# Gathering the first expert's 64 rows inside the mixing stage of a hybrid decoder step

## The chip, the cores and the metric

The kernel runs on one core of a Trainium2 chip. The metric is the device time of one execution in microseconds (us); the time of a kernel is the median of its runs. TensorE (PE), VectorE (DVE), ScalarE (ACT), GpSimd (POOL) and SyncE (SP) each follow an instruction stream of their own and meet through semaphores. SyncE, ScalarE and GpSimd also issue transfers, which all run on the same 16 DMA engines.

## The reference

One step of a decoder layer over 2048 prompt rows and 32 sample rows of width 1024: a combined input projection, a sparse attention and a state space scan, an output projection with a residual, and a hierarchical mixture of experts. What matters here is the end:

```python
h = h + jnp.concatenate([attn_out, ssd_out], axis=-1) @ w_out
h = h + hier_moe(rmsnorm(h, norm2_w), ...)
# hier_moe: a group of 4 by argmax, 2 of its 8 experts, their gates; for the rows of each expert:
hdn = jax.nn.silu(xb @ w_gate[e]) * (xb @ w_up[e])
yr = hdn @ w_down[e]
```

There are 32 experts with a hidden width of 512, so 6 MB of weights each. Each of the 2080 rows goes to two experts, and how many rows an expert gets depends on the data.

## The kernel before, in words

`trunk_step` runs nine stages one after the other. Each has its own tiles and semaphores, and a barrier of all engines ends it (L175 in `Alloc.__exit__`). The change concerns the mixing stage `mix_out` (L2627), the expert stage `experts` (L3059) and what is allocated around both (L3495).

**The mixing stage** walks over 17 tiles of up to 128 rows: output projection, residual, norm, router. The normed rows `xn` are stored to a scratch tensor `xn2` in DRAM and read back turned. For each tile TensorE also adds to a map of slots: each expert has 64 leading slots (LEAD), in two units of 32 (UPE = 2, BR = 32), and `pm` sums in PSUM which token sits in which of the 32 x 64 leading slots. The step for a tile is `unit_map` (L2975), two products of one-hot tiles that VectorE makes in `first_units` (L2862); each raises the semaphore `near_ok`. `near_ok` begins at 2, so it stands at NT + 2 = 19 when the map is complete. The last call is `unit_map(TILES)` on L3032, right after the total of the expert counts (L3031, `tot_ok`).

Behind the tiles VectorE does one long sequence by itself (L2927 to L2965). It reads the counts (L2929), works out how many further blocks of 32 rows each expert needs, their prefix sum (`blocks`, L2940), and from it a slot for each token (L2944 to L2950). Then it makes 34 one-hot tiles (L2958), from which TensorE builds the map of the later blocks in 34 products (L3036). While TensorE finishes, VectorE waits for `near_ok` and writes the first 64 columns of the row table `keep["rows"]` in four instructions, one per quarter row (L2959 to L2961). When the later map is done (`map_ok`) it writes the other 186 columns (L2964), and the stage ends. GpSimd has only the 17 small powers for the norm to do (L2766 to L2770) and is through long before.

**The expert stage** goes through the experts in order. For each, GpSimd gathers the 64 leading rows by the row table in two indirect transfers (`gather_first`, L3125 to L3127; 128 quarter rows each, tile `xgF`), VectorE transposes them (L3206), and TensorE makes the gate and up products (L3236). Then come activation (L3175), product (L3218), transposes (L3245) and down products (L3255). Rows beyond 64 come in small blocks of 32, at least two per expert (LEAST): the first is gathered by L3136 into `xg1`, further ones by L3145 into `xgS`, each behind a copy of its indices (L3134, L3143) and a drain of GpSimd. ScalarE stores the results to `yslot`; its copy of a small block's result (L3164) waits for the store of the block before.

The first thing that GpSimd does in the stage is `gather_first(0)` (L3129), and the first thing that VectorE does is to wait for it. SyncE issues the weight loads: those of expert 0 already in the mixing stage (L2759 to L2762), those of expert 1 and the gate and up weights of expert 2 at once after the barrier (L3106 to L3108), all later ones when TensorE has passed the expert whose buffer they take (`began`, `hF_t`).

## Time and profile before

| what | value |
|---|---|
| time, median of 3 runs | 3209.07 us (3208.27 to 3209.87) |
| the profiled execution | 3210.93 us |
| its span | 3208.7 us |
| TensorE busy | 2626.1 us, 82% |
| VectorE busy | 1603.4 us, 50% |
| ScalarE busy | 1120.9 us, 35% |
| GpSimd busy | 748.5 us, 23% |
| mean granted TensorE clock | 0.91 |
| mean DMA rate | 145 GB/s |
| mixing stage | from 1898 to 2244 us |
| expert stage | from 2244 to 3125 us |

The busy shares are means over nine stages with different limits, so they say little about a change at one seam. The profile divides the span into 40 slices of 80 us; this seam lies at the start of slice 29, the first of ten in which TensorE and the DMA engines are both busy. Below, PEld is TensorE's weight load, which overlaps its matmuls; SPq, ACTq and so on are an engine's queue of instructions that do no arithmetic; "idle before" tells how long the engine had done nothing and what ended that. Times from issue to landing belong to transfers. A record of fp32 matmuls is half of one product, so 34 products show as 68.

### The profile page before, as it was taken

How to read it: one execution, taken by the hardware profiler on the slowest of the kernel's cores; microseconds unless marked ns; L12 is line 12 of the kernel's file. 1: busy time of each engine (PE TensorE's matmuls, PEld its weight loads, DVE VectorE, ACT ScalarE, POOL GpSimd, SP SyncE). 2: the span in 40 equal slices, each digit the busy share in tenths (PEclk: the TensorE clock that was granted, in tenths of full speed). 3: DMA queues.
4: the chain of work that ended last, by engine and by line, in shares of the span. 5: the costliest groups of instructions: out<-in, count | busy, mean ns of one | idle time of the engine just before them, and what ended most of it. 6: DMA issues, size and time to landing. Idle time of an engine off the chain costs nothing. (4 is left out here: it accounts for less than half of the span.)

```text
span 3208.7 us, 53411 instructions
## 1 busy us (share of the span) xinstructions
PE 2626.1 (82%) x19445; PEld 1376.1 (43%) x19445; DVE 1603.4 (50%) x3920; ACT 1120.9 (35%) x2199; POOL 748.5 (23%) x897
## 2 busy tenths in 40 slices
PE   7998996885965656777897779996899999999980
PEld 3444443342642334555565544543444444444440
DVE  1147477686976689888884424566111111111107
ACT  1123263465644579875564310110111111111112
POOL 1313122031340333323333400000211112111115
PEclk9999998997977779888998889997999999999995
DMA  6010101011441323100004846541877767777738
GB/s 218 20 61 21 69 13 43 29 36 45 135 133 49 110 85 122 54 27 14 15 14 160 254 131 202 178 142 46 332 299 299 297 244 289 297 301 279 262 125 339
DMA packets 246940, 464.43 MB, mean 145 GB/s; under 512 B 38782, under 2 KB 105584, under 8 KB 246720
## 3 DMA queue, kind: packets, MB, share of 16 engines
q1 hardware_dynamic: 202028, 346.51, 30.2%
q0 software_dynamic: 26960, 86.99, 8.4%
q10 hardware_dynamic: 17732, 28.05, 2.4%
q8 instruction: 132, 2.16, 0.3%
q14 instruction: 88, 0.72, 0.1%
HBM read 365.98 MB, written 95.48 MB: 144 GB/s over the span
## 5 line engine op out<-in xcount | busy, mean ns | idle before, releaser
L792 PE MATMUL pj_cm<-pj_xT,pj_w 128*64 128x512 f32 (+1 forms) x1216 | 398.1, 603 | 8.0 <-ACT pj_xst L690 5.4
L792 PEld LDWEIGHTS pj_cm<-pj_xT,pj_w 128*64 128x64 f32 (+1 forms) x1216 | 154.0, 164 | 244.5 <-issue 231.8
L3210 DVE TENSOR_TENSOR ex_hidS<-ex_sgS,ex_pguS 128x128 f32<-128x128 f32 x85 | 24.5, 288 | 465.7 <-ACT ex_sgS L3154 465.7
L2029 ACT ACTIVATE ap_PT<-ap_TB 128x512 f32<-128x512 f32 (+3 forms) x320 | 154.5, 530 | 151.2 <-PE ap_TB L2293 150.3
L2281 PE MATMUL ap_SB<-keep_kT,ap_qs 64*128 64x512 f32 (+3 forms) x640 | 164.5, 620 | 51.4 <-DVE ap_m L2207 42.7
L2293 PE MATMUL ap_TB<-keep_const,ap_L 128*128 128x128 f32 x1088 | 167.0, 295 | 45.2 <-ACT ap_PT L2029 42.3
L2304 PE MATMUL ap_OB<-ap_PT,keep_V 128*64 128x128 f32 x2176 | 156.7, 306 | 46.1 <-ACT ap_PT L2029 46.1
L2293 PEld LDWEIGHTS ap_TB<-keep_const,ap_L 128*128 128x128 f32 x1088 | 123.8, 148 | 150.4 <-issue 64.9
L716 ACT ACTIVATE se_U<-se_sc,se_cand 128x512 bf16<-128x512 f32 (+4 forms) x141 | 162.1, 1151 | 62.9 <-DVEq L537 62.7
L516 DVE TENSOR_SCALAR_CACHE_REDUCE se_U<-se_sc,se_cand 128x384 bf16<-128x384 f32 (+7 forms) x162 | 165.0, 1050 | 12.9 <-issue 0.4
L2039 ACT ACTIVATE ap_L<-ap_L,ap_nm 128x128 f32<-128x128 f32 (+15 forms) x128 | 153.0, 1198 | 36.7 <-DVE ap_nm L2212 32.5
L2304 PEld LDWEIGHTS ap_OB<-ap_PT,keep_V 128*64 128x64 f32 x2176 | 139.0, 155 | 55.4 <-ACT ap_PT L2029 43.6
L2090 DVE TENSOR_SCALAR_CACHE_REDUCE ap_marks<-ap_sc,ap_cand 128x1664 bf16<-128x1664 f32 (+1 forms) x72 | 145.8, 2032 | 5.5
L3164 ACT ACTIVATE ex_yS<-ex_pyS 128x256 f32<-128x256 f32 x85 | 32.6, 383 | 286.0 <-DMA yslot<-ex_yS 251.4
L3218 DVE TENSOR_TENSOR ex_hidF<-ex_sgF,ex_pguF 128x256 f32<-128x256 f32 x32 | 13.5, 421 | 233.3 <-ACT ex_sgF L3175 233.3
L3016 PE MATMUL mo_po<-pre_wo,out_ost 128*128 128x512 f32 x256 | 121.4, 618 | 8.6 <-DMA out_ost<-attT 8.6
L2013 ACT ACTIVATE ap_marks<-ap_sc,ap_cand 128x1920 bf16<-128x1920 f32 (+1 forms) x62 | 120.7, 1947 | 9.0 <-DVEq L2100 9.0
L3016 PE MATMUL mo_po<-pre_wo,mo_catT 128*128 128x512 f32 (+1 forms) x272 | 122.3, 592 | 0.0
L3262 PE MATMUL ex_pguS<-ex_wgu,ex_xTS 128*32 128x256 f32 x1984 | 113.5, 381 | 2.0 <-DVE ex_xTS L3224 2.0
L819 PE MATMUL pj_zp<-pj_w,pj_xT 128*128 128x512 f32 x256 | 114.4, 600 | 0.0
L3143 POOL COPY ex_cur<-pre_rows 128x1 int32 x53 | 9.6, 182 | 431.6 <-DVE ex_xTS L3224 255.3
L423 POOL COPY pj_halo<-pj_xst 128x3 f32<-128x3 f32 x12 | 2.5, 206 | 452.6 <-ACT pj_xst L690 452.6
(621 smaller groups left out, 5060.3 us busy)
## 6 DMA issues: line engine op xcount, KB each, us to landing
pre_down_wd<-in_w_down SPq DMA_DIRECT2D x16, 2048.0 KB, 14.7
ex_wd<-in_w_down SPq DMA_DIRECT2D x16, 2048.0 KB, 14.8
pre_down_wgu<-in_w_gate SPq DMA_DIRECT2D x11, 2048.0 KB, 9.9
pre_down_wgu<-in_w_up SPq DMA_DIRECT2D x11, 2048.0 KB, 16.9
ex_wgu<-in_w_gate SPq DMA_DIRECT2D x11, 2048.0 KB, 9.7
ex_wgu<-in_w_up SPq DMA_DIRECT2D x11, 2048.0 KB, 14.8
pre_wo<-in_w_gate SPq DMA_DIRECT2D x10, 2048.0 KB, 10.2
pre_wo<-in_w_up SPq DMA_DIRECT2D x10, 2048.0 KB, 16.1
```

Of the source, the lines that this page charges most:

```text
L516: v.tensor_scalar(hits[s][:, 0:keys(h, s)], row_of(h, s), cand[:, s:s + 1].bitcast(F32), None, op, ALU.add, accum_out=cnt[:, s:s + 1])
L716: act_e.activation(hits[s][:, 0:keys(h, s)], row_of(h, s), ACT.Sign, bias=cand[:, s:s + 1].bitcast(F32), scale=-1.0, accum_out=cnt[:, s:s ...
L792: mm = pe.matmul(cm[u % 2][cols * n:cols * n + cols, 0:width_], w[:, k, c0:c0 + cols], xT[:, k, 0:width_], start=(k == 0), stop=(k == KD - 1))
L819: mm = pe.matmul(zp[s % 2][0:parts, :], xT[:, k, s * P:s * P + parts], w[:, k, WZ0:WX0], start=(k == 0), stop=(k == KD - 1))
L2013: s_.activation(hits[i][:, 0:keys(i)], row_of(i), ACT.Sign, bias=cand[:, i:i + 1].bitcast(F32), scale=-1.0, accum_out=cnt[:, i:i + 1])
L2029: s_.activation(PT[:, e, o:o + w], TB[t % 2][:, 0:w], ACT.Copy).then_inc(pt_ok, 1)
L2039: s_.activation(L[:, u % 2, e, 0:n], L[:, u % 2, e, 0:n], ACT.Exp, bias=nm[:, h:h + 1], accum_out=rs[:, j % 2, h:h + 1]).then_inc(exp_ok, 1)
L2090: v.tensor_scalar(hits[s][:, 0:keys(s)], row_of(s), cand[:, s:s + 1].bitcast(F32), None, op, ALU.add, accum_out=cnt[:, s:s + 1])
L2281: pe.matmul(SB[:, 2 * (use % 2) + e, 0:w], qs[hs, j % 2, c, :], keep["kT"][hs, o:o + w], start=True, stop=True).then_inc(s_ok, 1)
L2293: mm = pe.transpose(TB[t % 2][:, at:at + P], L[:, u % 2, e, o + at:o + at + P], ident)
L2304: mm = pe.matmul(OB[HD * e:HD * e + HD, P * c:P * c + P], keep["V"][:, kb, HD * e:HD * e + HD], PT[:, e, P * kb:P * kb + P], start=(kb == ...
L3016: mm = pe.matmul(po[par][n][r, :], att, wo[:, k, 512 * n:512 * n + 512], start=(k == 0), stop=(k == KD - 1))
```

## The change

The four instructions that write the first 64 columns of the row table move up in VectorE's sequence, with their wait for `near_ok`: from behind the 34 one-hot tiles to right behind the counts, ahead of the drain and the shift on L2931. The last of them raises a new semaphore, `lead_ok`. GpSimd waits for it behind its last power and then issues the two gathers of expert 0, still inside the mixing stage. The tile `xgF` and its semaphore are therefore allocated around both stages. The gather itself becomes a function of its own, `gather_lead`, which the expert stage goes on using for experts 1 to 31; its call for expert 0 is gone there. Nothing that is computed changes.

```diff
--- before.py
+++ after.py
@@ -2678,7 +2678,7 @@
         po = [[a.ps(f"po{m}{n}") for n in range(2)] for m in range(2)]
         pl, pr = a.ps("pl"), a.ps("pr")
         names = ("w_in", "n_in", "io_in", "cd_t", "cd_ok", "ct_ok", "o_ok", "h_ok", "sq_ok", "ms_ok", "pow_ok", "xn_ok", "xt_ok", "cd_in", "l_ok", "l_cp", "ngm_ok",
-                 "gx_ok", "d_ok", "ex_ok", "a_ok", "r_ok", "r_cp", "tot_ok", "oh_ok", "map_ok", "one_ok", "near_ok", "go")
+                 "gx_ok", "d_ok", "ex_ok", "a_ok", "r_ok", "r_cp", "tot_ok", "oh_ok", "map_ok", "one_ok", "near_ok", "lead_ok", "go")
         sm = {n: a.sem(n) for n in names}
         c_in, s_in, x_in, q_in, st = ([a.sem(f"{n}{i}") for i in range(2)] for n in ("c_in", "s_in", "x_in", "q_in", "st"))
         free = a.sem("free")
@@ -2768,6 +2768,8 @@
                 pool.tensor_tensor(rstd[:], ms[:], keep["half"][:, 0:1], ALU.pow).then_inc(sm["pow_ok"], 1)
             pool.wait_ge(sm["ms_ok"], NT)
             pool.tensor_tensor(rstd[0:DEC, :], ms[0:DEC, :], keep["half"][0:DEC, 0:1], ALU.pow).then_inc(sm["pow_ok"], 1)
+            pool.wait_ge(sm["lead_ok"], 1)
+            gather_lead(pool, io, keep, 0)
 
         @block.scalar
         def _(s):
@@ -2927,6 +2929,10 @@
             v.tensor_scalar(later[:], rank[:].rearrange("p t k -> p (t k)"), float(LEAD), None, ALU.is_ge)
             v.wait_ge(sm["tot_ok"], 1)
             v.tensor_scalar(cnti[:], pr[:, 64:64 + NEXP], float(BR - 1 - LEAD), None, ALU.add)
+            v.wait_ge(sm["near_ok"], NT + 2)
+            for q in range(4):
+                ins = v.tensor_scalar(keep["rows"][32 * q:32 * q + 32, 0:UNITS], pm[0:BR, 0:UNITS], 4.0, float(q), ALU.mult, ALU.add)
+            ins.then_inc(sm["lead_ok"], 1)
             v.drain()
             v.tensor_scalar(cnti[:], cnti[:], SHIFT, None, ALU.arith_shift_right)
             v.drain()
@@ -2956,9 +2962,6 @@
             for i in range(2 * NT):
                 r = slice(0, rows_of(i // 2))
                 v.tensor_scalar(oneblk[r, i, :], iota[r, 0:MAXS], blkf[r, i:i + 1], keep["tok"][r, i // 2:i // 2 + 1], ALU.is_equal, ALU.mult).then_inc(sm["oh_ok"], 1)
-            v.wait_ge(sm["near_ok"], NT + 2)
-            for q in range(4):
-                v.tensor_scalar(keep["rows"][32 * q:32 * q + 32, 0:UNITS], pm[0:BR, 0:UNITS], 4.0, float(q), ALU.mult, ALU.add)
             v.wait_ge(sm["map_ok"], 1)
             for q in range(4):
                 v.tensor_scalar(keep["rows"][32 * q:32 * q + 32, UNITS:UNITS + MAXS], pl[0:BR, 0:MAXS], 4.0, float(q), ALU.mult, ALU.add)
@@ -3056,6 +3059,15 @@
     return keep["V"][:].rearrange("p t d -> p (t d)")[:, 0:D]
 
 
+def quarter_rows(io):
+    return io["xn2"].rearrange("r (q c) -> (r q) c", q=4)
+
+
+def gather_lead(pool, io, keep, e):
+    for u in range(UPE):
+        pool.indirect_dma_start(keep["xgF"][:, u, :], None, quarter_rows(io), bass.IndirectOffsetOnAxis(ap=keep["rows"][:, UPE * e + u:UPE * e + u + 1], axis=0)).then_inc(keep["xgF_in"], 16)
+
+
 def experts(nc, io, keep):
 
 
@@ -3067,20 +3079,20 @@
         wd = [keep["ew_d"], a.sb("wd", [P, DE // P, D])]
         rows = keep["rows"]
         cur = [a.sb(f"cur{n}", [P, 1], I32) for n in range(2)]
-        xgF, xg1, xgS = a.sb("xgF", [P, UPE, D // 4]), a.sb("xg1", [P, D // 4]), a.sb("xgS", [P, D // 4])
+        xgF, xg1, xgS = keep["xgF"], a.sb("xg1", [P, D // 4]), a.sb("xgS", [P, D // 4])
         xTF, xTS = a.sb("xTF", [P, KD, UPE, BR]), a.sb("xTS", [P, KD, BR])
         sgF, hidF = a.sb("sgF", [P, DE // 2]), a.sb("hidF", [P, DE // 2])
         sgS, hidS = a.sb("sgS", [P, DE // 4]), a.sb("hidS", [P, DE // 4])
         hTF, hTS = a.sb("hTF", [P, 2, 2, LEAD]), a.sb("hTS", [P, 4, BR])
         yF, yS = a.sb("yF", [P, D // 2]), a.sb("yS", [P, D // 4])
         pguF, phF, pyF, pguS, phS, pyS = (a.ps(n) for n in ("pguF", "phF", "pyF", "pguS", "phS", "pyS"))
-        names = ("xgF_in", "xF_ok", "began", "guF_ok", "sgF_ok", "hidF_ok", "hF_t", "hF_ok", "yF_ok", "yF_cp", "yF_st",
+        names = ("xF_ok", "began", "guF_ok", "sgF_ok", "hidF_ok", "hF_t", "hF_ok", "yF_ok", "yF_cp", "yF_st",
                  "xgS_in", "xS_ok", "guS_ok", "sgS_ok", "hidS_ok", "hS_t", "hS_ok", "yS_ok", "yS_cp", "yS_st", "go")
         sm = {n: a.sem(n) for n in names}
         gu_in = [keep["ew_gu_in"], a.sem("gu_in1"), a.sem("gu_in2")]
         d_in = [keep["ew_d_in"], a.sem("d_in")]
         block = a.block()
-        quarters = io["xn2"].rearrange("r (q c) -> (r q) c", q=4)
+        quarters = quarter_rows(io)
 
         def first_small(eng, e):
 
@@ -3122,11 +3134,6 @@
 
         @block.gpsimd
         def _(pool):
-            def gather_first(e):
-                for u in range(UPE):
-                    pool.indirect_dma_start(xgF[:, u, :], None, quarters, bass.IndirectOffsetOnAxis(ap=rows[:, UPE * e + u:UPE * e + u + 1], axis=0)).then_inc(sm["xgF_in"], 16)
-
-            gather_first(0)
             for e in range(NEXP):
                 lo = first_small(pool, e)
                 if e:
@@ -3137,7 +3144,7 @@
                 if e + 1 < NEXP:
                     if e == 0:
                         pool.wait_ge(sm["xF_ok"], 1)
-                    gather_first(e + 1)
+                    gather_lead(pool, io, keep, e + 1)
                 with more_small(pool, e, lo) as b:
                     pool.wait_ge(sm["xS_ok"], b)
                     pool.tensor_copy(cur[1][:], rows[:, ds(b + UNITS, 1)])
@@ -3202,7 +3209,7 @@
         @block.vector
         def _(v):
             def turn_first(e):
-                v.wait_ge(sm["xgF_in"], 16 * UPE * (e + 1))
+                v.wait_ge(keep["xgF_in"], 16 * UPE * (e + 1))
                 v.transpose(xTF[:].rearrange("p k h t -> p h k t"), xgF[:].rearrange("p h (k t) -> p h k t", t=32)).then_inc(sm["xF_ok"], 1)
 
             def hidden_small(b):
@@ -3494,6 +3501,7 @@
                     attend_sample(nc, io, keep)
                 with Alloc(nc, "pre_down") as d:
                     keep["hx"] = d.sb("hx", [P, 2, D])
+                    keep["xgF"], keep["xgF_in"] = d.sb("xgF", [P, UPE, D // 4]), d.sem("xgF_in")
                     keep["ew_gu"], keep["ew_d"] = d.sb("wgu", [P, KD, 2, DE]), d.sb("wd", [P, DE // P, D])
                     for name in names[len(early):]:
                         if name != "attend_sample":
```

## Rows read from the trace of the kernel before

**Rows 1.** Busy time by stretches: us, each engine's busy time, granted clock, DMA share, GB/s.

```profile
2253.00:2262.00 9.00, 8.67 (x32) 2.73 (x31) 0.45 (x1) 0.27 (x1) 3.09 (x5) 0.81 1.04 417
...
2800.00:3000.00 200.00, 194.28 (x2296) 89.81 (x2286) 22.11 (x55) 25.80 (x82) 37.81 (x56) 1.00 0.77 289
```

**Rows 2.** Timeline, end of the mixing stage: start us, us, engine, line, what, idle before.

```profile
2223.02 0.60 PE L2980 MATMUL mo_pm<-mo_oneunit,mo_oneof 32*32 32x64 f32 x4 [1.47 <-DVE mo_oneunit L2881]
2223.13 0.18 DVE L2931 TENSOR_SCALAR mo_cnti<-mo_cnti 128x32 int32<-128x32 int32 x1
...
2228.36 9.82 DVE L2958 TENSOR_SCALAR pre_wo<-mo_iota,mo_blkf,keep_const 128x186 f32<-128x186 f32 x34
...
2228.79 12.85 PE L3036 MATMUL mo_pl<-pre_wo,mo_onerow 128*32 128x186 f32 x68 [5.17 <-DVE pre_wo L2958]
...
2238.11 0.89 DVE L2961 TENSOR_SCALAR pre_rows<-mo_pm 32x64 int32<-32x64 f32 x4
...
2241.68 1.41 DVE L2964 TENSOR_SCALAR pre_rows<-mo_pl 32x186 int32<-32x186 f32 x4 [2.68 <-PE mo_pl L3036]
```

**Rows 3.** Instructions of the barrier's line (L175) between mixing and expert stage.

```profile
L175 DVEq EVENT_SEMAPHORE  x1: 21/21/21, 2244.0 to 2244.0; - x1
```

**Rows 4.** Timeline, start of the expert stage.

```profile
2244.76 1.01 POOL L3127 DMA_INDIRECT ex_xgF<-xn,pre_rows  x1 [46.63 <-POOLq L175]
...
2246.07 0.95 POOL L3127 DMA_INDIRECT ex_xgF<-xn,pre_rows  x1 [0.30 <-issue]
...
2251.97 0.71 DVE L3206 STREAM_TRANSPOSE ex_xTF<-ex_xgF 128x512 f32<-128x512 f32 x1 [8.88 <-DMA ex_xgF<-xn,pre_rows]
2252.34 8.10 SPq L198 DMA_DIRECT2D pre_wo<-in_w_up  x1
2252.79 0.98 POOL L3136 DMA_INDIRECT ex_xg<-xn,ex_cur  x1 [5.57 <-issue]
...
2252.83 8.84 PE L3236 MATMUL ex_pguF<-pre_down_wgu,ex_xTF 128*64 128x512 f32 x32 [11.19 <-DVE ex_xTF L3206]
...
2258.94 0.45 DVE L3216 STREAM_TRANSPOSE ex_xTS<-ex_xg 128x256 f32<-128x256 f32 x1 [6.26 <-DMA ex_xg<-xn,ex_cur]
...
2261.75 0.97 POOL L3145 DMA_INDIRECT ex_xgS<-xn,ex_cur  x1 [2.02 <-issue]
...
2262.99 3.66 PE L3262 MATMUL ex_pguS<-pre_down_wgu,ex_xTS 128*32 128x256 f32 x64
...
2268.73 0.45 DVE L3224 STREAM_TRANSPOSE ex_xTS<-ex_xgS 128x256 f32<-128x256 f32 x1 [1.34 <-DMA ex_xgS<-xn,ex_cur]
...
2270.43 3.66 PE L3262 MATMUL ex_pguS<-pre_down_wgu,ex_xTS 128*32 128x256 f32 x64
...
2298.45 7.09 PE L3236 MATMUL ex_pguF<-pre_wo,ex_xTF 128*64 128x512 f32 x32
```

**Rows 5.** Products of the late slot map (L3036), busy time by stretches, PEclk granted.

```profile
2230.00:2232.00 2.00, 2.00 (x8) 1.16 (x7) 0.50 0.00 0
...
2234.00:2236.00 2.00, 2.00 (x15) 1.37 (x14) 1.00 0.00 0
```

**Rows 6.** Last stage, VectorE's additions (L3374) and GpSimd's gathers (L3334): ns minimum/median/maximum.

```profile
L3374 DVE SCALAR_TENSOR_TENSOR keep_kT<-co_ya,keep_gate,keep_kT x2: 1284/1317/1350, 3132.5 to 3136.2; 128x1024 f32<-128x1024 f32 x2
...
L3334 POOL DMA_INDIRECT co_yb<-yslot,keep_slot x17: 866/948/2020, 3127.3 to 3186.1; - x17
```

**Rows 7.** The barrier ahead of the mixing stage, and VectorE's first instruction behind it.

```profile
L175 DVEq EVENT_SEMAPHORE  x1: 21/21/21, 1898.2 to 1898.2; - x1
...
1898.36 0.17 DVE L2797 MEMSET mo_ones<- 128x128 f32 x1 [5.10 <-PEq L175]
```

**Rows 8.** DMA issues from 2240 to 2260 us: KB, us from issue to landing.

```profile
pre_wo<-in_w_up SPq DMA_DIRECT2D x1, 2048.0 KB, 24.2
```

**Rows 9.** Waits from 2240 to 3100 us: total us, times, longest us.

```profile
ACT ex_yS L3164 <- DMA yslot<-ex_yS: 248.1, 62, 7.9
...
PE ex_pyF L3255 <- issue: 22.2, 15, 3.3
```

## The prediction

> **What bounds the kernel now.** I read four views, from wide to narrow. First the busy time of each engine by stretches. In the expert stage TensorE is the bound: of the 200 us from 2800 to 3000 it is busy for 194.28 us, at a granted clock of 1.00 [rows 1]. So whatever moves the first matmul of that stage should move its end, unless a transfer or a store sits on the path. Second the timeline of the last 20 us of the mixing stage: VectorE and TensorE hand one chain to each other, from the total of the expert counts to the last write of the row table [rows 2]. Third the barrier between the stages, which VectorE passes at 2244.0 [rows 3]. Fourth the timeline of the first 27 us of the expert stage [rows 4]. There the reader is to see a hole: the barrier opens at 2244.0, but the first matmul starts at 2252.83, after 11.19 us of idle TensorE. In the hole stand two gathers on GpSimd (2244.76 and 2246.07), their flight until VectorE can start at 2251.97, one transpose of 0.71 us and a hand-over. This change is about that hole. It cannot be worth more than the 8.83 us between barrier and first matmul plus what the idle time costs TensorE in clock.
>
> **What the change adds ahead of the barrier.** VectorE now waits, after the counts, for the near half of the slot map, and writes 64 columns of the row table in four instructions. The matmuls that finish this map start at 2223.02 and take 0.60 us, so the wait ends at 2223.62; the four writes take 0.89 us [rows 2]. The next instruction of the chain, the shift of the counts, started at 2223.13 and can now start at 2224.6, with some 0.1 us of drain: 1.5 us later. Behind it on VectorE is the whole computation of slots and blocks, and behind that TensorE's 34 products that build the late half of the map. In the old place the four writes cost nothing: VectorE then waited 2.68 us for the last of those products [rows 2], so taking them away there gives nothing back. The wait just grows to 3.6 us. The sum of this part is a barrier at 2245.5 instead of 2244.0.
>
> This 1.5 us has a margin, since TensorE is the slower of the two in those products. It made 8 matmul records in 2.00 us while the granted clock was 0.50 (1.2 GHz), and 15 in 2.00 us at 1.00 (2.4 GHz) [rows 5]. The engine was at the lower level from the start at 2228.79 until between 2232 and 2234. At the higher level it keeps pace with VectorE (0.289 us per one-hot table, 9.82 over 34 [rows 2]) and cannot catch up. At the lower level a product takes 0.50 us, so each microsecond there costs 1 - 0.289 / 0.50 = 0.42 us. A slow stretch half as long or half as long again, some 2 us, moves the end by 0.8 us either way. I take 1.5 us, with 0.7 and 2.3 as ends.
>
> **The two gathers in their new place.** GpSimd has been idle for 46.63 us when it issues them now [rows 4]. In the new place it issues them from about 2224.6 to 2227.1 (0.95 us each and 0.30 between). From the second issue to VectorE's start was 5.90 us before [rows 4], so the rows lie in SBUF near 2232, some 13 us ahead of the barrier. Their flight is hidden by the slot arithmetic and the products. If that cover were gone, the wait at the start of the next stage would be back, up to the same 5.9 us. Nothing is queued behind them on GpSimd in this stage, and SyncE's and ScalarE's queues are not passed.
>
> Beside them VectorE runs the two long instructions of the slot arithmetic. In the last stage two VectorE instructions with two tiles of 1024 columns as input took 1284 and 1350 ns with gathers running beside them. It was the gathers that stretched there, from 948 ns in the median up to 2020 ns [rows 6]. So I cost VectorE nothing (the difference of its two would be 0.07 us), and GpSimd up to 2 us, which its 13 us of margin hide.
> The Trainium skill has a rule here that speaks against the change (SBUF — State Buffer, Who interferes with whom): a VectorE instruction with two SBUF inputs and a GpSimd instruction that reads SBUF share a port pair, and the one that comes second stands still until the first is done. By it VectorE could be the one held, and the gain would be the 4.7 us of the rival below, which is priced from rows; by the rows above it is 6.6 us. The trace so far shows GpSimd held.
>
> **The start of the expert stage.** After the barrier VectorE's transpose has its data. A VectorE whose first instruction waits for nothing started 0.2 us after the barrier of the mixing stage (1898.2 to 1898.36) [rows 7]. So the transpose runs from 2245.7 to 2246.4, and TensorE follows 0.15 us behind, as it does now (2252.68 to 2252.83): first matmul at 2246.55, 6.3 us earlier. The weights of expert 0 are no obstacle: they were loaded in the middle of the mixing stage.
>
> The 32 matmuls took 8.84 us, where a later expert's took 7.09 us [rows 4]; the granted clock of the stretch 2253 to 2262 was 0.81 [rows 1]. TensorE came out of 11.19 us of idle time. It will now come out of 3.4 us (2243.15 to 2246.55), after products at the higher clock. Between 7.1 us (clock kept) and 8.84 us (clock as before) I take 8.3 us. It is nearer the slow end, since 3.4 us is just longer than the longest pause that down products make in the loop, 3.3 us [rows 9], where the clock stays near 1.00 [rows 1]. So the gate and up product ends at 2254.85. From its end to the first matmul of the small block (2261.67 to 2262.99) lay 1.32 us of activation, product and transposes. The small block thus starts at 2256.2 instead of 2262.99, 6.8 us earlier. With the two ends it is 2255.0 or 2256.7, so 8.0 or 6.3 us.
>
> **What is late next.** Two other gathers are still issued behind the barrier. The first small block's rows go out at 2252.79 and are ready for VectorE at 2258.94, 6.15 us later [rows 4]. GpSimd sat idle for 5.57 us ahead of it, from the copy of the indices on; it drains there, and the first expert's gathers were still flying. Now nothing flies. The first gather stood 0.76 us behind the barrier; for a copy, a drain and the issue I put 1.4 to 1.9 us there, an estimate between that row and twice it with the 0.30 us between two gathers. So the issue is at 2246.9 to 2247.4 and the rows are there by 2253.5, transposed by 2254.0. They are needed at 2256.2: hidden, by 2 us. The second small block's rows were issued 8.96 us after the first's (2252.79 to 2261.75) and ready 6.98 us later at 2268.73; the transpose of 0.45 us ended 1.25 us before their matmuls began at 2270.43 [rows 4]. Now the issue is at about 2256.1, the rows ready at 2263.1 and turned at 2263.5; TensorE wants them at 2256.2 + 7.44 = 2263.6. The margin is gone, and with the ends above TensorE waits 0 to 1.1 us. I take 0.2 us. This is what caps the gain: a faster first product would only wait here.
>
> Of the weights, the last of the three loads that start at the barrier was issued at 2252.34 [rows 4] and landed 24.2 us later [rows 8], at 2276.5; with the barrier it comes 1.5 us later, 2278. Expert 2 needs it at 2298.45 [rows 4], in future near 2291.9. It stays hidden by 14 us.
>
> **The sum.** Earlier start of the small block 6.8 us, less 0.2 us of wait, is 6.6 us; the 1.5 us ahead of the barrier are already in it. The profiled execution took 3210.93 us, its span 3208.7; a like one would take 3204.3. The median of the runs is 1.9 us lower, 3209.07, so the prediction is 3202.5 us. That is 0.206% and stands almost on the line of 0.2% (6.4 us, 3202.65), about what a measurement of this kernel can tell from no change.
>
> **Rivals.**
> *Given back in the expert loop.* The first experts run 6.6 us earlier, their weight loads at the barrier 1.5 us later, on DMA engines that are full (share 1.04, 417 GB/s from 2253 to 2262 [rows 1]). ScalarE's copy of a small block's result waits for the store of the one before it: 248.1 us in 62 waits, the longest 7.9; TensorE pays for some of them, 22.2 us in 15 waits, at most 3.3 each [rows 9]. If the stores of experts 1 and 2 meet more of the burst, one wait of 3.3 us more leaves a gain of 3.3 us (3205.8), two leave none (3209.1). For it speaks the full DMA, against it that each store and each later load follows the matmuls and moves with them. Chance 0.2.
> *VectorE held by the gathers.* Two holds of 0.95 us, one per gather, on the slot chain: the barrier moves by 3.4 us, the gain is 4.7 us, 3204.4. Rows 6 speak against it. Chance 0.08.
> *The hole is not where I see it.* Something else that the gathers hide, such as TensorE's or VectorE's own start in the new block, needs the same 8 us. Then only the 1.5 us are left: 3210.6. Against it speaks the start within 0.2 us [rows 7]. Chance 0.05.
> *Slower.* The same chain of stores decides, but in a lasting way: every expert's copy meets the weight load of a later expert, because the loads start at a slightly different point of the stores. With four new waits of 3.3 us or more the loss is 13.2 against 6.6 us of gain: 3215.7. Against it speaks that loads and stores both follow TensorE, so their distance stays once the first burst is through. Chance 0.05.
>
> **How the numbers follow.** The forecast itself has 0.62. Its ends are a gain of 7.9 us (the second small block's rows at the early end, 7.1, and a barrier 0.8 us earlier) and 5.5 us (a product of 8.84 us, 6.3, and a barrier 0.8 us later). Waits in the later loop that fall differently I put at one microsecond to either side, less than a third of the longest. The range 3199.8 to 3207.0 holds these, the held VectorE and half of the give-back: a little over 8 in 10. Of the 0.62 I put 0.48 beyond 0.2%, for the point lies just past the line but a few waits that fall otherwise can add as well; with 0.02 from the give-back that is 0.50 faster. Slower is the last rival, 0.05; the rest is 0.45.
>
> **What would show it.** Right: the four row writes stand at about 2223.7, the shift of the counts 1.5 us later than now; gathers at 2224.6; the barrier 1.5 us later; the transpose 0.2 us and the first matmul about 1 us behind the barrier; the first small block's gather about 1.5 to 2 us behind it; TensorE's total wait in the expert loop unchanged. Wrong: a gap ahead of the second small block of more than 1.1 us, slot arithmetic that takes longer than now, a first product at 1.2 GHz throughout with the barrier more than 2.3 us late, or new waits of ScalarE's copies for stores in experts 1 to 4.

## The result, and the profile after

The changed kernel takes 3215.62 us (median of 20 runs), the kernel before 3208.97 us in the same session: a ratio of 1.0017, interval 1.0011 to 1.0024. By the medians it is **slower by 6.6 us** (3.5 to 7.7 by the interval), where I forecast it faster by 6.6. The profiled execution took 3214.89 us, its span 3213.1 us.

First the place that I looked at most: the timeline of the changed kernel at the end of the mixing stage and the start of the expert stage (start us, us, engine, line, what, idle before). Lines answer to [rows 2] and [rows 4].

```profile
2220.32 0.90 DVE L2934 TENSOR_SCALAR pre_rows<-mo_pm 32x64 int32<-32x64 f32 x4 [0.60 <-PE mo_pm L2983]
2221.31 0.18 DVE L2937 TENSOR_SCALAR mo_cnti<-mo_cnti 128x32 int32<-128x32 int32 x1
2221.50 1.01 POOL L3068 DMA_INDIRECT pre_down_xgF<-xn,pre_rows  x1 [26.72 <-DVE pre_rows L2934]
...
2222.82 0.95 POOL L3068 DMA_INDIRECT pre_down_xgF<-xn,pre_rows  x1 [0.30 <-issue]
2222.83 1.30 DVE L2950 TENSOR_TENSOR mo_big<-mo_o,mo_base 128x1088 f32<-128x1088 f32 x1
2224.21 1.28 DVE L2952 TENSOR_REDUCE mo_slotf<-mo_big 128x34 f32<-128x1088 f32 x1
...
2226.64 9.82 DVE L2964 TENSOR_SCALAR pre_wo<-mo_iota,mo_blkf,keep_const 128x186 f32<-128x186 f32 x34
...
2227.07 13.49 PE L3039 MATMUL mo_pl<-pre_wo,mo_onerow 128*32 128x186 f32 x68 [6.78 <-DVE pre_wo L2964]
...
2240.59 1.41 DVE L2967 TENSOR_SCALAR pre_rows<-mo_pl 32x186 int32<-32x186 f32 x4 [4.13 <-PE mo_pl L3039]
...
2243.08 0.71 DVE L3213 STREAM_TRANSPOSE ex_xTF<-pre_down_xgF 128x512 f32<-128x512 f32 x1 [1.08 <-PEq L175]
...
2244.09 9.59 PE L3243 MATMUL ex_pguF<-pre_down_wgu,ex_xTF 128*64 128x512 f32 x32 [3.53 <-DVE ex_xTF L3213]
...
2254.99 3.66 PE L3269 MATMUL ex_pguS<-pre_down_wgu,ex_xTS 128*32 128x256 f32 x64
...
2261.51 0.45 DVE L3231 STREAM_TRANSPOSE ex_xTS<-ex_xgS 128x256 f32<-128x256 f32 x1 [2.11 <-DMA ex_xgS<-xn,ex_cur]
```

The reader sees that the change does what it says. The row writes stand early, the gathers follow, and VectorE's long instruction beside the second gather takes 1.30 us. TensorE starts 1.07 us behind the first weight load (issued at 2243.02) instead of 8.75 us (2252.83 less 2244.08). The hole is gone, and so is the gain.

Second, the timeline of the changed kernel around the two stores of small results that ScalarE's copies in experts 1 and 2 wait for (ACTq: ScalarE's DMA issues, SPq: SyncE's; `ex_yF` is an expert's result for its 64 leading rows, 256 KB, `ex_yS` that of a small block, 128 KB):

```profile
2262.93 1.20 ACTq L3196 DMA_DIRECT2D yslot<-ex_yF  x1
...
2268.64 1.09 ACTq L3177 DMA_DIRECT2D yslot<-ex_yS  x1
2269.10 0.37 SPq L198 DMA_DIRECT2D pre_down_wgu<-in_w_gate  x1
2269.51 5.66 SPq L198 DMA_DIRECT2D pre_down_wgu<-in_w_up  x1
...
2282.81 0.38 ACT L3171 ACTIVATE ex_yS<-ex_pyS 128x256 f32<-128x256 f32 x1 [7.27 <-DMA yslot<-ex_yS]
...
2283.57 5.19 PE L3262 MATMUL ex_pyF<-ex_wd,ex_hTF 128*64 128x512 f32 x16 [2.66 <-issue]
...
2295.14 1.06 ACTq L3177 DMA_DIRECT2D yslot<-ex_yS  x1
...
2310.75 0.38 ACT L3171 ACTIVATE ex_yS<-ex_pyS 128x256 f32<-128x256 f32 x1 [8.69 <-DMA yslot<-ex_yS]
...
2311.51 6.57 PE L3262 MATMUL ex_pyF<-pre_down_wd,ex_hTF 128*64 128x512 f32 x16 [4.08 <-issue]
```

The same steps in the timeline of the kernel before:

```profile
2270.94 1.20 ACTq L3189 DMA_DIRECT2D yslot<-ex_yF  x1
...
2276.64 1.09 ACTq L3170 DMA_DIRECT2D yslot<-ex_yS  x1
2277.26 0.37 SPq L198 DMA_DIRECT2D pre_down_wgu<-in_w_gate  x1
...
2285.36 0.38 ACT L3164 ACTIVATE ex_yS<-ex_pyS 128x256 f32<-128x256 f32 x1 [1.66 <-PE ex_pyS L3276]
...
2289.03 3.65 PE L3255 MATMUL ex_pyF<-ex_wd,ex_hTF 128*64 128x512 f32 x16
...
2310.51 0.39 ACT L3164 ACTIVATE ex_yS<-ex_pyS 128x256 f32<-128x256 f32 x1 [4.52 <-DMA yslot<-ex_yS]
...
2311.29 3.65 PE L3255 MATMUL ex_pyF<-pre_down_wd,ex_hTF 128*64 128x512 f32 x16
```

Before, the store of 2276.64 is off by the time that ScalarE wants its tile again, and the copy waits for TensorE alone. After, the store of 2268.64 holds the copy until 2282.81, 14.2 us after its issue; the copy waits 7.27 us for it. ScalarE runs in order, so the copy of the activations (the next instruction) is late as well, and TensorE stands 2.66 us for it. Then it pays a second time: its down product takes 5.19 us instead of 3.65. Together 4.2 us, which is all that expert 1 got longer (its period from first product to the next expert's grew from 22.27 to 26.52 us). Expert 2 pays 4.08 us of wait and 2.92 us of slow product; its period grew from 28.26 to 34.90.

Why the store is late stands in the windows: busy time per stretch, and at the end granted clock, DMA share, GB/s. First the changed kernel, then the kernel before.

```profile
2270.00:2275.00 5.00, 5.00 (x24) 1.44 (x20) 0.00 (x0) 0.00 (x0) 0.98 (x1) 1.00 1.05 408
2275.00:2280.00 5.00, 5.00 (x88) 2.85 (x90) 1.04 (x2) 0.38 (x1) 1.53 (x3) 1.00 1.05 408
2280.00:2285.00 5.00, 2.34 (x24) 0.85 (x14) 0.15 (x1) 0.94 (x3) 1.52 (x2) 0.83 1.07 406
...
2310.00:2315.00 5.00, 3.49 (x10) 1.17 (x12) 0.73 (x2) 0.94 (x3) 0.18 (x1) 0.56 0.85 338
```

```profile
2275.00:2280.00 5.00, 4.89 (x35) 1.99 (x29) 0.45 (x1) 0.55 (x2) 1.15 (x2) 1.00 0.45 118
2280.00:2285.00 5.00, 5.00 (x48) 1.97 (x44) 1.04 (x2) 0.38 (x1) 0.05 (x1) 1.00 1.03 396
```

Before, the store comes out when the burst of three weight loads, which starts at the barrier, is just through: from 2275 to 2280 the DMA engines are less than half busy. After, the experts start 7.7 us earlier against the same burst, the store comes out inside it, the next load is put right behind, and the engines are full in one stretch. The granted clock says where the slow products come from: its mean is 0.83 and 0.56 of 2.4 GHz in the stretches from 2280 to 2285 and from 2310 to 2315, in which a wait ends and the product behind it begins at 1.2 GHz (0.50 from 2284 to 2286).

Expert 2's store (2295.14) comes when the burst itself is over: the last of its three loads was issued at 2251.40 and landed 27.6 us later, at 2279.0. What queued up behind the burst is not over. The down weights of expert 2 are issued earlier than before (2277.35 against 2285.53, or 34.3 us behind the first weight load against 41.5), but they take longer to land, as the issues from 2270 to 2290 us show (KB each, us to landing; first the changed kernel, then the kernel before):

```profile
pre_down_wd<-in_w_down SPq DMA_DIRECT2D x1, 2048.0 KB, 22.5
```

```profile
pre_down_wd<-in_w_down SPq DMA_DIRECT2D x1, 2048.0 KB, 15.4
```

So in both kernels they land 56.8 us behind the first weight load: up to here the loads as a whole have not moved with the experts. The copy of expert 2 goes on at 2310.75, against 2310.51 before. By then the whole lead is used up, and the slow product comes on top.

The books of the two profiled executions: mixing stage from barrier to barrier 348.7 us against 345.8 (+2.9); barrier to first matmul -7.7; experts 0 to 8, from the first product of expert 0 to that of expert 9, 244.12 against 233.33 (+10.8); experts 9 to 30 605.5 against 602.7 (+2.8); the end -0.4. Stages ahead of the mixing stage happened to end 3.9 us earlier. The sum is +4.4 us to rounding, as the spans have it (3213.1 and 3208.7); without that 3.9 it is 8.3, beside 6.6 by the medians.

One more thing shows in the barrier's line. First the changed kernel, then the kernel before:

```profile
L175 SPq DRAIN  x12: 7/7/11, 759.3 to 3212.0; - x12
```

```profile
L175 SPq DRAIN  x11: 7/7/11, 759.7 to 3208.0; - x11
```

There is a twelfth barrier. The block that now holds the gathered rows (`pre_down`) had no semaphore before; with the new one its exit clears semaphores and passes a barrier of its own. I had not seen that.

### The profile page after: what moved, and what is told of

Read it like the earlier page. It is cut to its first block and busy times, and to the rows that moved or that the text cites. A ratio compares the mean times of both kernels' runs of the same rounds, so it can differ in the third digit from the quotient of the medians.

```text
span 3213.1 us, 53424 instructions
## 1 busy us (share of the span) xinstructions
PE 2629.3 (82%) x19445; PEld 1369.3 (43%) x19445; DVE 1603.0 (50%) x3920; ACT 1120.6 (35%) x2199; POOL 747.6 (23%) x897
## 5 line engine op out<-in xcount | busy, mean ns | idle before, releaser
L792 PEld LDWEIGHTS pj_cm<-pj_xT,pj_w 128*64 128x64 f32 (+1 forms) x1216 | 153.8, 164 | 244.2 <-issue 231.6
## 6 DMA issues: line engine op xcount, KB each, us to landing
ex_wd<-in_w_down SPq DMA_DIRECT2D x16, 2048.0 KB, 15.6
ex_wgu<-in_w_up SPq DMA_DIRECT2D x11, 2048.0 KB, 15.6
```

Of the source, the lines that this page charges most:

```text
L792: mm = pe.matmul(cm[u % 2][cols * n:cols * n + cols, 0:width_], w[:, k, c0:c0 + cols], xT[:, k, 0:width_], start=(k == 0), stop=(k == KD - 1))
```

## The experiments

**Theory (backlog).** The burst of loads at the barrier does not move with TensorE, so an earlier start puts the first stores into it; each late store costs TensorE a wait and then a slow product. **Rivals:** the chain ahead of the barrier or the extra barrier costs the time; or **phase**, any shift of loads against stores redraws the waits, with no order.

**1. The row writes alone, in the kernel before.**

```diff
  v.tensor_scalar(cnti[:], pr[:, 64:64 + NEXP], ...)
+ v.wait_ge(sm["near_ok"], NT + 2)
+ for q in range(4):
+     v.tensor_scalar(keep["rows"][32 * q:32 * q + 32, 0:UNITS], pm[0:BR, 0:UNITS], ...)
```

The same lines go from their old place; the gathers stay in the expert stage.

> Of the change only the four row writes move up, with their wait; the gathers stay behind the barrier. If the cost sits in the longer chain of the mixing stage (rival 1), this kernel is as slow as the whole change, some 6 us above the kernel before. If the stores of the expert stage take the gain back (theory), it costs 1.5 to 2.9 us alone, and the expert stage is as long as before, about 881 us from barrier to barrier.

Measured: 1.0007, 0.9997 to 1.0017 (3212.27 us against 3208.57). The mixing stage takes 349.0 us as in the changed kernel; expert 1 takes 22.26 us and expert 2 27.90 us. The chain costs 2 to 3 us and brings none of the waits.

**2. The change without the twelfth barrier.**

```diff
- keep["xgF"], keep["xgF_in"] = d.sb("xgF", ...), d.sem("xgF_in")
+ keep["xgF"] = d.sb("xgF", ...)        # semaphore from the block outside
```

> The whole change, with the new semaphore allocated one level further out, where semaphores are cleared anyway. The trace of the change counts one barrier more than before (12 against 11), at its very end. If that barrier were the loss (rival 2), this kernel is level with before or faster, 3203 to 3209 us. By the theory it is worth only the time of one clear and one barrier, 0.5 to 1.2 us, and some 5 us remain.

Measured: 1.0020, 1.0012 to 1.0029. Eleven barriers, and no time won that can be told: the barrier is not where the loss is. Experts 1 and 2 take 26.68 and 34.87 us, so the pattern of the changed kernel comes back in another execution.

**3. The start held back.**

```diff
+ v.wait_ge(sm["xgS_in"], 16)           # rows of the first small block
  turn_first(0)
```

> The whole change, but VectorE's first transpose also waits for the rows of the first small block, so TensorE starts about 7 us later, as late behind the barrier as before. If an earlier start is a gain that other costs outweigh (rivals 1 and 2, the clock), holding it makes the kernel slower still, by some 6 us, to 3221. By the theory, in which the early experts run into the weight loads of the barrier and their stores wait, holding brings the old phase back: the loss of experts 1 and 2 goes (4.25 and 6.64 us in the trace of the change), and the kernel is no slower than the change, 3211 to 3215 us.

Measured: 1.0002, 0.9994 to 1.0011 (3210.06 us). The change without the twelfth barrier, measured beside it, took 3214.85: this kernel is 4.8 us *faster* by the medians, with a start 7.3 us later (8.41 us behind the first load). From the timeline of this kernel:

```profile
2275.55 1.09 ACTq L3177 DMA_DIRECT2D yslot<-ex_yS  x1
...
2284.09 0.38 ACT L3171 ACTIVATE ex_yS<-ex_pyS 128x256 f32<-128x256 f32 x1 [1.63 <-PE ex_pyS L3284]
```

Chain, extra barrier and early gathers are all still in it; only the early start is gone, and the copy waits for TensorE again. That the early start itself makes the loss is shown.

**4. A second result tile**, so that a copy need not wait for the store right ahead of it, in the kernel before and in the changed one.

```diff
- yS = a.sb("yS", [P, D // 4])
+ yS, yL = a.sb("yS", ...), a.sb("yL", ...)   # yS: an expert's first copy, yL: those in its block loop
```

> The kernel before with the second result tile, as the control for the changed kernel with two tiles (3207.9 us). If the waits of the static copies for stores are all that took the gain back, the change is worth its 6 us between these two kernels, and this one stands near 3214 us. If stores that follow each other inside one expert take over as the wait (the trace of the changed kernel with two tiles has such waits of up to 14.4 us), this one stands level, 3204 to 3210 us.

> The whole change, and the last small block of an expert is copied to a tile of its own with its own semaphore, so that ScalarE's copy at the start of the next expert no longer waits for the store of the block before. By the theory the waits ahead of the down products go (26.3 us in 14 waits in the trace of the change, 22.2 in 15 before) and with them what the change gave back: 15 to 30 us faster than the change, so 3186 to 3200 us. If stores have nothing to do with it, the time stays at 3215 us.

Measured: in the kernel before 0.9974, 0.9963 to 0.9986 (3201.83 us), in the changed one 1.0002, 0.9993 to 1.0011 (3207.88 us). Neither is what I expected: the changed kernel gained some 7 us instead of 15 to 30, and the kernel before gained too, and more, so that with two tiles the change costs some 8 us, each measured against the kernel before beside it. Expert 1 of the changed kernel is down to 22.26 us and experts 0 to 8 to 236.2 (234.1 in the kernel before with two tiles). Its waits show what took over:

```profile
ACT ex_yL L3172 <- DMA yslot<-ex_yL: 115.8, 17, 14.4
...
PE ex_pyS L3287 <- ACT ex_hTS L3166: 26.9, 6, 6.4
```

In an expert of three or more blocks two copies still share the second tile. The changed kernel also lost 10.8 us in experts 9 to 30 (610.4 against 599.6), which the burst does not explain; that part, and with it most of what the change costs with two tiles, stays open. The second tile without the change is the fastest kernel of this study, ahead of both.

**5. All later gate and up loads put later**, from the expert's first matmul to its first transposes, in both kernels; and the same with two tiles and no extra barrier.

```diff
- sp.wait_ge(sm["began"], e - 1)
+ sp.wait_ge(sm["hF_t"], e - 1)
```

> The kernel before, with the gate and up weights of an expert asked for at the transposes of the expert two ahead (some 8 us later) instead of at its first matmul, so that the store issued with that first matmul has the DMA engines for itself. By the theory most of the 22.2 us of waits ahead of the down products go: 10 to 22 us faster than before. If weight loads don't hold the stores up, the time stays at 3209 us; if loads then come too late, TensorE waits for weights and it is slower.

> The changed kernel with the same later weight loads. By the theory the first experts no longer meet load 3 on the way of their store, so the change gains here what it was forecast to gain: this kernel is 4 to 7 us faster than the kernel before with later loads. If the loss has another cause, it is slower than that one by some 6 us, as without the later loads.

> The changed kernel with later loads, the second result tile and without the extra barrier. If both remedies act on different waits (copies at the start of an expert, copies inside one), it is the fastest of all, 3180 to 3195 us. If one covers the other, it is level with the changed kernel with later loads alone.

Measured: 1.0246 (1.0228 to 1.0264), 1.0231 (1.0207 to 1.0255) and 1.0220 (1.0201 to 1.0240). A miss: the gate and up weights of one expert and the down weights of the one ahead of it, 6 MB, now start at the same moment, and the kernels lose 73 to 81 us. The third is level with the second, one of the two outcomes expected for it. With this order the changed kernel lies 7.6 us below the kernel before by the medians, but the intervals overlap, so I lean on it for nothing.

**6. Only the load that the first store meets held back**: SyncE issues expert 3's weights when that store has landed.

```diff
+ if e == 3:
+     sp.wait_ge(sm["yS_st"], 32)
```

> The kernel after, but SyncE issues the gate and up weights of expert 3 only once the store that stands right before them (the small block's result, 2268.64 in the trace of the changed kernel) has landed; nothing else differs. Theory (this one load, 0.4 us behind the store on DMA engines that are still full with the burst of the barrier, is what the change collides with): the store lands by about 2277, when the first three loads are through, ScalarE's copy in expert 1 waits for TensorE and no longer 7.27 us for the store, the period of expert 1 falls from 26.5 to 22.3 us and that of expert 2 from 34.9 to about 28.3; some of the 10.8 us may be given back in expert 3 (22.3 against 26.3 before), so 5 to 10 us faster than the change: a ratio to the kernel before of 0.9985 to 1.0005. Rival (the loss belongs to the experts running closer together, whichever load stands where): expert 1 is freed but the wait moves to expert 2 or 3, the sum of the periods stays at 848 to 851, the ratio at 1.0013 to 1.0022.

> The same hold of expert 3's gate and up weights in the kernel before. There the store is issued at 2276.64, when the first three loads are just through, and the load would have followed at about 2277: the store lands in 2 to 3 us. Theory: expert 1 keeps its 22.3 us, the rest moves by at most 2 us, a ratio of 0.9993 to 1.0007, so that the change is worth a gain of 4 to 7 us between this run and the other one with the same hold. Rival (a held load is worth as much here as there, so it tells nothing of the change): this kernel too gains 5 us or more, 0.9985 or less.

Measured: changed kernel 1.0020 (1.0011 to 1.0028), kernel before 1.0024 (1.0015 to 1.0033). My theory in this form fell, and the rival's picture came out. From the timeline of the changed kernel with the hold (in this execution the stage began 5.7 us later):

```profile
2274.38 1.09 ACTq L3179 DMA_DIRECT2D yslot<-ex_yS  x1
...
2286.24 0.39 ACT L3173 ACTIVATE ex_yS<-ex_pyS 128x256 f32<-128x256 f32 x1 [4.95 <-DMA yslot<-ex_yS]
2286.28 0.37 SPq L198 DMA_DIRECT2D pre_down_wgu<-in_w_gate  x1
...
2313.91 0.38 ACT L3173 ACTIVATE ex_yS<-ex_pyS 128x256 f32<-128x256 f32 x1 [9.96 <-DMA yslot<-ex_yS]
...
2314.67 6.19 PE L3264 MATMUL ex_pyF<-pre_down_wd,ex_hTF 128*64 128x512 f32 x16 [5.35 <-issue]
```

The store holds the copy for 11.9 us after its issue with no load behind it: the burst ahead of it suffices (its last load, issued at 2257.20, landed 27.6 us later, at 2284.8). Expert 1 is freed (22.66 us), but the held load has to be moved all the same and now meets the stores of experts 2 and 3 (35.79 and 28.43 us, against 34.90 and 22.26 in the changed kernel). In the kernel before the store took 4.0 us at most, expert 2 grew from 28.26 to 31.44 us and the kernel lost 8 us. A load held back is work put off, not taken away.

**7. Every later load held for the store ahead of it**, in both kernels.

```diff
+ lo = first_small(sp, e - 2)
+ sp.wait_ge(sm["yS_st"], 16 * lo)
```

> The kernel after, with every later gate and up load (experts 3 to 31) held until the small block's store issued right before it has landed. Theory (what the stores wait for in all the loop is the load that is issued next to them, and weights have slack): ScalarE's waits for stores fall from 248 us by at least a third, the periods of the later experts come nearer to 22.3 or 27.8, and the kernel is 6 to 14 us faster than the change: ratio 0.9970 to 1.0000. Rival (as in the runs with the loads put later, a held load meets the next store or the down weights instead): the waits only change place, ratio 1.001 to 1.010.

> The same hold of all later gate and up loads in the kernel before. Theory: it gains where stores met loads before (4.5 us in expert 2 and some of the later ones), ratio 0.9975 to 1.0000, and stands 3 to 7 us above the changed kernel with the same hold, since the early start is then kept. Rival: the waits only change place, 1.001 to 1.010, and the two kernels with the hold stand where they stood without it, the change some 6 us slower.

Measured: 1.0277 (1.0262 to 1.0292) and 1.0275 (1.0262 to 1.0289). A miss for theory and rival alike: the down weights, issued behind the held loads in SyncE's queue, land 25 us after their issue instead of 15, and stores inside an expert meet them.

**8. A shorter burst**: half of expert 2's gate and up weights left out.

```diff
- load_gate_up(sp, io, wgu[2], 2, gu_in[2])
+ sp.dma_start(wgu[2][:, 0:KD // 2, n, :], ...)   # n = 0, 1: the first half of each
```

> The kernel after, but the gate and up weights of expert 2 (the last of the three loads that start at the barrier) are only half loaded: 2.1 MB of 4.2 are left out, so expert 2's numbers come partly from what lay in the tile. At the 408 GB/s of the trace the burst is 5.1 us shorter and ends near 2269 instead of 2274. Theory (backlog: the early start loses because the burst, which starts at the barrier whatever the start, is not through when the first stores are issued): the store of 2268.6 finds the burst gone, expert 1 takes 22.3 us instead of 26.5, the change keeps its early start, and this kernel stands 3 to 8 us below the kernel before with the same half load; ratio 0.9970 to 0.9998. Rival (phase: any shift of loads against stores makes other waits, of the same size on the mean): the waits move to experts 2 and 3, ratio 1.0005 to 1.0020, and not below the other one.

> The kernel before with the same half load of expert 2's gate and up weights. Its store of 2276.6 met no burst (through at 2276.5), so a burst that ends 5.1 us earlier changes expert 1 by nothing. Theory (backlog): 0 to 3 us faster than the kernel before, from expert 2 or 3; ratio 0.9990 to 1.0002. Rival (phase): moves by 3 us or more in either direction, 0.9988 or less or 1.0010 or more.

Measured: changed kernel 0.9994 (0.9982 to 1.0006), kernel before 0.9998 (0.9985 to 1.0010). From the changed kernel with the half load, its timeline and then one row of its windows:

```profile
2272.05 1.09 ACTq L3181 DMA_DIRECT2D yslot<-ex_yS  x1
...
2281.10 0.38 ACT L3175 ACTIVATE ex_yS<-ex_pyS 128x256 f32<-128x256 f32 x1 [2.14 <-DMA yslot<-ex_yS]
```

```profile
2270.00:2275.00 5.00, 5.00 (x43) 1.93 (x37) 0.69 (x2) 0.55 (x2) 0.41 (x2) 1.00 0.62 184
```

The store now comes out into a gap of the DMA engines (share 0.62), with the start as early as in the change (1.06 us). It still takes up to 9.0 us to land, and the copy waits 2.14 us for it, but that no longer reaches TensorE: expert 1 takes 22.26 us. Expert 2 takes 30.33, where the kernel before with the half load takes 27.83. The half load is worth 7 to 8 us to the changed kernel (1.0017 in the first measurement, 1.0020 in experiment 2, 0.9994 now) and nothing to the kernel before. So the changed kernel no longer loses to the kernel before, and it is the length of the burst that decides it. The 3 to 8 us of gain that the backlog theory expected did not show, though: the difference is 2.7 us by the medians, inside both intervals.

**9. The start later by a known amount**, with multiplications of the gathered rows by 1.0 ahead of the first transpose.

```diff
+ if e == 0:
+     for _ in range(3):                # 16 in the second kernel
+         v.tensor_scalar(xgF[:], xgF[:], 1.0, None, ALU.mult); v.drain()
```

> The kernel after with three multiplications of the gathered rows by 1.0 on VectorE ahead of the first transpose, some 0.6 us each: the first matmul comes 1.9 us later, the loads stay. Theory (backlog): the store behind expert 1's first matmul moves to 2270.5 and lands with the burst and the load behind it at about the same moment as in the changed kernel (2282.8), so expert 1 takes 24 to 26 us in place of 26.5 and the loss shrinks by what the start is later: the total as the changed kernel, within 2 us, ratio 1.0010 to 1.0024. Rival (phase): 5 us or more away from it.

> The kernel after with sixteen of these multiplications: the first matmul comes 10 us later than in the changed kernel, 3 us later than in the run that held the start for the small block's rows. Theory (backlog): once the start is late enough for the burst, more delay saves nothing: experts 1 and 2 take 22.3 and 27.8 us as there, and the total is that run's and 3 us, ratio 1.0005 to 1.0016. Rival (phase): it falls anywhere between 0.998 and 1.004, with other experts waiting.

Measured: 1.0020 (1.0008 to 1.0033) with three, 1.0010 (0.9999 to 1.0022) with sixteen. The delays came out at 1.4 and 8.1 us. Experts 1 and 2 take 24.82 and 34.19 us with three, 22.26 and 27.84 with sixteen, as backlog expected. By its time, the kernel with three stands level with the change and speaks against phase, which put it 5 us or more away; the one with sixteen fits either theory. Each profile's time from the first product of expert 0 to that of expert 9, against the start behind the first weight load, for all kernels with one result tile and the loop's loads in their old order (and the two with expert 3's load held):

| kernel | start, us | experts 0 to 8, us | ratio |
|---|---|---|---|
| before | 8.75 | 233.33 | 1 |
| rows alone | 8.65 | 233.42 | 1.0007 |
| change, start held | 8.41 | 231.58 | 1.0002 |
| change, 16 multiplications | 9.14 | 233.42 | 1.0010 |
| before, half load | 8.70 | 232.64 | 0.9998 |
| before, load 3 held | 9.32 | 235.79 | 1.0024 |
| change | 1.07 | 244.12 | 1.0017 |
| change, no extra barrier | 1.06 | 243.45 | 1.0020 |
| change, 3 multiplications | 2.44 | 240.62 | 1.0020 |
| change, load 3 held | 1.06 | 240.76 | 1.0020 |
| change, half load | 1.06 | 234.74 | 0.9994 |

Every start at 8.4 us or later gives 231.6 to 235.8 us, every early start 240.6 to 244.1, but for the one with the short burst. That is the order that backlog asks for and phase does not. In experts 9 to 30 the same kernels scatter from 602.7 to 609.4 us with no such order; there phase may well rule, and a few microseconds of each ratio are its doing.

## Why the prediction was wrong

**The start of the expert stage: right.** Transpose 0.1 us behind the barrier (2243.08 and 2243.0), first matmul 1.09 us behind it (1.05 forecast). The clock step was mis-sized: the first product took 9.59 us, not 8.3, longer than either end that I had set (7.1 and 8.84). So the second small block began 7.0 us earlier relative to the barrier (19.4 us behind it instead of 26.4) and without a stall, where 8.1 were forecast. Less the 2.9 us of the mixing stage, 4.1 us of the forecast 6.6 were there at this point, and more than that was lost behind it.

**The gathers: right.** VectorE was not held: its two long instructions took 1.30 and 1.28 us, as before (1.29 and 1.29). Only the first of them stands beside a gather, the second one, issued at 2222.82; the other begins at 2224.21, when that is over. By the rule of the Trainium skill (SBUF — State Buffer, Who interferes with whom) one of the two engines could have stood still; this trace shows no lock on VectorE's side and no longer gather either (1.01 and 0.95 us as in [rows 4]).

**What the change adds ahead of the barrier: a little low.** 1.5 us forecast, ends 0.7 and 2.3; in these two executions the stage grew by 2.9. The step itself came out as said: from the count's addition to its shift 1.76 us instead of 0.24, 1.5 more. Another 0.6 us is the product of the late map, 13.49 us instead of 12.85 [rows 2]. The rest is within what this stage differs by from one execution to the next: over all traces it takes 345.8 to 349.6 us with the old order (six, median 346.6) and 348.2 to 349.2 with the early writes (twelve, median 348.7), so some 2 us more. The twelfth barrier was overlooked; the run without it bounds it to nothing that can be measured.

**What is late next: the step that failed.** I asked whether each *load* was still hidden ("It stays hidden by 14 us") and it was. I did not ask what the burst does to the *stores* that are issued inside it. The rival *given back in the expert loop* named the right mechanism, and I held against it that "each store and each later load follows the matmuls and moves with them". That leaves out the three loads that hang on the barrier, and all that queues up behind them. Moved 7.7 us towards it, expert 1's store fell into the burst and expert 2's into the loads behind it: the two experts took 4.25 and 6.64 us longer (table above, half load and held start). I had priced this at one or two waits of 3.3 us, and given it a chance of 0.2.

**The price of a wait: mis-sized.** I counted waits at 3.3 us, the longest in the loop, and nothing for the clock. Here a pause of 2.66 us made the product behind it 1.54 us longer, one of 4.08 us 2.92 longer: these two cost 1.6 and 1.7 times their length. That is no rule. In the kernel before, a pause of 2.43 us was followed by a slow product (granted clock 0.50 from 2342 to 2344), the longest one, 3.28 us, was not (1.00 from 2390 to 2394):

```profile
2342.05 5.18 PE L3255 MATMUL ex_pyF<-ex_wd,ex_hTF 128*64 128x512 f32 x16 [2.43 <-issue]
...
2391.48 3.65 PE L3255 MATMUL ex_pyF<-ex_wd,ex_hTF 128*64 128x512 f32 x16 [3.28 <-issue]
```

What tells the two apart is not shown here.

**The last rival hit the number and not the reason.** It gave 3215.7 us for four new waits in a lasting pattern; measured 3215.6. That it came so close is luck. The loss sits in the first nine experts (+10.8 of it, against +2.8 in the 22 behind them), and of these in experts 1 and 2 (+4.25 and +6.64), so it was the start of the stage and no lasting pattern. Nor does the view of waits show it as a lasting one. ScalarE's total wait for stores, which I had taken for the sign, did not move (251 us in either kernel between 2240 and 3140); TensorE's did, from 22.2 to 26.3 us [rows 9].

## What to carry to other kernels

Ahead of an earlier start, list what does *not* move with it: here three loads that hang on the barrier. Ask of each transfer that is issued in their shadow, stores above all, what stands ahead of it in its own queue and who waits for it to land: here 12 to 16 us beside the loads, in place of 4. Price a wait of TensorE with the slower product that may stand behind it. A wait in a loop can be worth more than a hole ahead of it: a second result tile gave 0.9974. It did not set the early start free, though: with two tiles the change still cost some 8 us, and why is open.

## What I had not expected of the hardware

**A store runs at half speed beside the loads, and a small one first waits for the large one in its queue.** 128 KB held their copy for 14.2 us in expert 1 of the changed kernel, 15.6 us in expert 2, 11.9 us with no load behind them, and took at most 4.0 us when the burst was just through (experiment 6). ScalarE's queue (q10) had got the 256 KB of `ex_yF` 5.7 us earlier (2262.93 and 2268.64 above). The queue's packets, MB and share of the time of 16 engines, first by itself (kernel before with expert 3's load held, 2275.5 to 2278 us), then beside SyncE's loads (q1; changed kernel, 2270 to 2272.5 us):

```profile
q10 hardware_dynamic: 59, 0.12, 13.1%
```

```profile
q1 hardware_dynamic: 463, 0.95, 97.4%
q10 hardware_dynamic: 31, 0.06, 6.5%
```

By itself the queue takes as much time as two of the 16 engines have, and beside the loads half of that, with half the packets. The Trainium skill (DMA: Bandwidth & Descriptors, Queues, rings and completion order) says that an engine takes turns between its queues packet by packet. The trace agrees, if the stores of these stretches run on two engines only; which engine moved a packet it does not tell. At these rates the 384 KB of the two stores take 8 us alone and 15.5 us beside the loads, an estimate from the packets above; in the changed kernel they fill the queue from 2267.1 to 2282.5. The same section says that the completion signal lands only after all earlier writes of that engine, whichever queue they came from; this trace does not need that for the late store, since the queue's last packet stands 0.3 us ahead of the copy (2282.81). Whether the small store would be in time with the large one on another queue was not tried.

**The loop bears late loads badly.** Holding all the later loads for stores, or putting them at the transposes, cost 73 to 92 us (1.0220 to 1.0277).
